# First products of a stage from x times the norm's weights, with the factor per token applied behind them

## The chip, the core and the metric

The kernel runs on one core of a Trainium2 chip, in one launch. The metric is the time of one execution in microseconds (us), as the device counts it, and the median of three such runs stands for the kernel. The core's engines are PE (TensorE, matrix products), DVE (VectorE), ACT (ScalarE), POOL (GpSimd) and SP (SyncE, which here only issues transfers).

## The reference

256 tokens of width 1024 go through a mixer `a`, an MLP, a mixer `c` and an MLP, each with a norm ahead of it and one behind it; then, with 16 more tokens in front (272 columns), through two mixers `ab` and `cd` that have only a norm ahead, and a last norm. All is float32.

```python
def rms_norm(x, g):
    y = x * lax.rsqrt(jnp.mean(x * x, axis=-1, keepdims=True) + EPS)
    return y * g
...
for layer in range(2):                      # mixer_a, then mixer_c
    h = rms_norm(x, norm_mix_pre[layer])
    m = mixer(h, ...)                       # first thing in it: h @ w_in
    x = x + rms_norm(m, norm_mix_post[layer])
    h = rms_norm(x, norm_mlp_pre[layer])
    r = relu(h @ mlp_w1[layer])
    x = x + rms_norm((r * r) @ mlp_w2[layer], norm_mlp_post[layer])
```

A norm is x times g per feature, times one factor per token, 1/rms. So `rms_norm(x, g) @ w` is `(x * g) @ w` with each token's row multiplied by its factor.

## The kernel before

The state x lies transposed (`t.xT`, in the trace `residual`): features on 128 partitions in eight blocks k, tokens along the row. A float32 product is made of three faster ones: each operand is rounded to a `high` part and a `low` remainder, and `multiply` gives high by high, high by low and low by high. One such group of three for a weight tile of 128 x 128 is called a tile here. The weights come by DMA in chunks of 1 MB into a ring of four (SP). ACT casts each half of a chunk (eight tiles) to `weights_high`, DVE subtracts to get `weights_low` (a "split"), and PE multiplies. There is room for four halves; `weights.behind(group)` on ACT and on DVE issues casts and splits up to four halves past the end of that group, and each cast waits until PE is done with the half whose place it takes. Each engine's program is written out by hand and runs strictly in its order, with semaphores between the engines.

Between two stages stands a chain in which every engine waits for another:

- `post_square` (ACT) and `post_pair` (DVE) of the last pair of output blocks, then its product with ones on PE, which sums over features for every token;
- the root on ACT (`root`: Ln, then Exp) and four DVE operations in `newton`;
- `after_branch`: for each pair of blocks a multiplication on DVE (L1140), two additions to x, one on DVE (L1143) and one on POOL (L2337), the square on ACT (L700), the pair's sum on DVE (L1108), and its product with ones;
- root and `newton` again; then for each block k the scaling (`pre_scale`, L1121), the rounding on ACT (`round_h`, L710) and the remainder, on DVE for even k (L1118) and on POOL for odd k (L2331);
- only then the first product of the next stage. `products_together` takes several output tiles at once, block by block of k, so that PE can begin with k = 0.

While it waits, PE runs dummy products (`keep_clock`, L1803). Ahead of `cd` and of the last norm there is no norm behind the mixer, so only the second half of this chain stands there.

## Time and profile before

| what | value |
|---|---|
| three runs | 1308.93, 1308.91, 1303.02 us; median 1308.91 |
| the profiled execution | 1302.3 us, of which the span 1301.0 us |
| PE busy | 1191.5 us, 92% of the span |
| DVE, ACT, POOL busy | 57%, 42%, 5% |
| mean granted clock of PE | 0.928 of full speed |

The profile is of one execution, whose time lies 0.5% below the median. Busy shares are means over all stages. A matmul's end is modelled, so a busy PE also stands for one that works at half its clock or on dummies.

### The profile page before, as it was taken

To read this page: it belongs to the slowest core of one execution; us is meant where nothing else is said; L and a number is where in the kernel's file an instruction comes from. 1 tells how busy PE (TensorE), PEld (TensorE's weight loads), DVE (VectorE), ACT (ScalarE), POOL (GpSimd) and SP (SyncE) were. 2 spreads that over 40 slices of the span, in tenths; PEclk is the share of its full clock that TensorE was granted. 3 is DMA by queue.
4 is the path that set the end of the run, shared out by engine and by line. 5 is a ranking of instruction groups with operands and counts; after the bars stand their busy time and mean duration, and the time that the engine had idled before them with its cause. 6 is when DMAs were issued, how large, how long until landed. Compare 5 with 4: busy or idle time off the path is not lost.

```text
span 1301.0 us, 19727 instructions
## 1 busy us (share of the span) xinstructions
PE 1191.5 (92%) x8234; PEld 1064.5 (82%) x8234; DVE 745.4 (57%) x1325; ACT 543.6 (42%) x946; POOL 63.1 (5%) x75
## 2 busy tenths in 40 slices
PE   8998879999979997897999997998997989899996
PEld 7896669999979995576999997886996688798456
DVE  5487577554567447757755456553467556174324
ACT  4344435444433335643544443342344333045531
POOL 1000010000012000001000001200000100000200
PEclk8998989999989888998999998897799999599899
DMA  7433124545532440022455553221342033043000
GB/s 288 177 129 130 35 96 162 194 170 191 191 129 90 139 160 1 1 99 98 144 183 193 195 181 144 90 95 44 118 155 105 1 129 130 1 152 140 1 1 33
DMA packets 23033, 153.38 MB, mean 118 GB/s; under 512 B 2360, under 2 KB 4552, under 8 KB 5152
## 3 DMA queue, kind: packets, MB, share of 16 engines
q1 hardware_dynamic: 20912, 145.76, 31.4%
q10 hardware_dynamic: 1632, 4.64, 1.0%
q0 software_dynamic: 400, 1.72, 0.4%
q8 instruction: 65, 1.06, 0.3%
q14 instruction: 24, 0.20, 0.0%
HBM read 151.04 MB, written 1.07 MB: 117 GB/s over the span
## 4 chain that ended last, share of the span: by engine, by line
PE 79%; DVE 11%; ACT 6%; issue 2%; DMA 1%; ACTq 0%; POOL 0%; DVEq 0%
PE psum L1775 70%; PE psum L2103 2%; PE psum L2105 2%; ACT weights_high L664 1%; ACT c_prob L762 1%; PE psum L2011 1%; DVE branch_out L1140 1%; DVE squares L1108 1%; DVE weights_low L1066 1%; DVE c_stat L1201 1%; DVE squares L1121 1%; DVE c_raw L1195 1%; DMA params<-params_dram 1%; ACT c_turned L770 1%; PE psum L2177 1%
## 5 line engine op out<-in xcount | busy, mean ns | idle before, releaser
L1066 DVE TENSOR_TENSOR weights_low<-weight_ring,weights_high 128x1024 fp32r<-128x1024 f32 x275 | 335.7, 1224 | 362.5 <-ACT weights_high L664 361.8
L664 ACT CAST weights_high<-weight_ring 128x1024 fp32r<-128x1024 f32 x275 | 287.5, 1048 | 408.8 <-PE psum L1775 397.2
L1775 PE MATMUL psum<-operand_high,weights_high 128*128 128x256 f32 (+1 forms) x1432 | 416.2, 291 | 12.4 <-DVE operand_low L1118 4.7
L1775 PE MATMUL psum<-operand_high,weights_low 128*128 128x256 f32 (+1 forms) x1432 | 410.1, 286 | 0.0
L1775 PE MATMUL psum<-operand_low,weights_high 128*128 128x256 f32 (+1 forms) x1432 | 410.1, 286 | 0.0
L1775 PEld LDWEIGHTS psum<-operand_high,weights_high 128*128 128x128 f32 x1432 | 276.6, 193 | 17.5 <-DVE operand_low L1228 5.7
L1775 PEld LDWEIGHTS psum<-operand_low,weights_high 128*128 128x128 f32 x1432 | 275.5, 192 | 0.8
L1775 PEld LDWEIGHTS psum<-operand_high,weights_low 128*128 128x128 f32 x1432 | 276.2, 193 | 0.0
L1775 PE MATMUL psum<-hidden_high,weights_high 128*128 128x256 f32 x512 | 143.9, 281 | 0.0
L1775 PE MATMUL psum<-hidden_high,weights_low 128*128 128x256 f32 x512 | 143.1, 279 | 0.0
L1775 PE MATMUL psum<-hidden_low,weights_high 128*128 128x256 f32 x512 | 143.1, 279 | 0.0
L1775 PEld LDWEIGHTS psum<-hidden_high,weights_high 128*128 128x128 f32 x512 | 96.3, 188 | 0.1
L1775 PEld LDWEIGHTS psum<-hidden_low,weights_high 128*128 128x128 f32 x512 | 96.2, 188 | 0.1
L1775 PEld LDWEIGHTS psum<-hidden_high,weights_low 128*128 128x128 f32 x512 | 96.2, 188 | 0.0
L1775 PE MATMUL psum<-squares,ones 128*128 128x256 f32 (+1 forms) x120 | 48.3, 516 | 40.7 <-DVE squares L1108 26.4
L1775 PEld LDWEIGHTS psum<-squares,ones 128*128 128x128 f32 x120 | 24.5, 240 | 52.9 <-DVE squares L1108 34.9
L1775 PE MATMUL psum<-weights_high,operand_high 128*128 128x512 f32 (+2 forms) x144 | 53.8, 374 | 0.0
L1775 PE MATMUL psum<-weights_low,operand_high 128*128 128x512 f32 (+2 forms) x144 | 53.4, 371 | 0.0
L1775 PE MATMUL psum<-weights_high,operand_low 128*128 128x512 f32 (+2 forms) x144 | 53.3, 370 | 0.0
L2337 POOL TENSOR_TENSOR residual<-residual,branch_out 128x256 f32<-128x256 f32 x16 | 15.4, 961 | 734.8 <-DVE branch_out L1140 734.8
L1803 PEld LDWEIGHTS psum<-ones 128*128 128x128 f32 x250 | 45.6, 278 | 2.6 <-POOL zero_one L2347 1.0
L1803 PE MATMUL psum<-ones 128*128 128x128 f32 x250 | 45.0, 360 | 1.0 <-POOL zero_one L2347 1.0
(357 smaller groups left out, 1490.1 us busy)
## 6 DMA issues: line engine op xcount, KB each, us to landing
weight_ring<-weights_dram SPq DMA_DIRECT2D x138, 1024.0 KB, 4.8
constants<-constants_dram ACTq DMA_DIRECT2D x1, 2084.0 KB, 8.5
d_bias<-by_distance_dram POOLq DMA_DIRECT2D x1, 1664.0 KB, 8.0
residual<-x_t_dram ACTq DMA_DIRECT2D x2, 512.0 KB, 7.5
out_t<-squares SPq DMA_DIRECT2D x1, 1024.0 KB, 4.6
constants<-constants_dram ACTq DMA_DIRECT2D x1, 1009.0 KB, 9.8
params<-params_dram ACTq DMA_DIRECT2D x1, 347.0 KB, 8.3
identity<-constants_dram ACTq DMA_DIRECT2D x1, 64.0 KB, 7.9
```

Of the source, the lines that this page charges most:

```text
L664: nc.scalar.copy(t.w_high[:, n % SPLITS, :], raw).then_inc(s.weights_rounded, 1)
L762: ins = act.activation(prob[:, i % PROBS, c0:c1], raw[:, i % RAWS, c0:c1], ACT.Exp, bias=stat[:, i % PROBS, n:n + 1], accum_out=stat[:, i ...
L770: act.copy(turned[:, u % TURNED, :], bank(2 + u % 2)[:, 0:3 * P]).then_inc(s.unit_copied, 1)
L1066: nc.vector.tensor_tensor(t.w_low[:, n % SPLITS, :], raw, t.w_high[:, n % SPLITS, :].bitcast(F32), ALU.subtract).then_inc(s.weights_split, 1)
L1108: dve.tensor_tensor(t.sq[:, k, toks], t.sq[:, k, toks], t.sq[:, k + 1, toks], ALU.add).then_inc(s.pre_paired, 1)
L1121: dve.scalar_tensor_tensor(t.sq[:, k, toks], t.xT[:, k, toks], gain[:, k:k + 1], rstd, ALU.mult, ALU.mult).then_inc(s.h_scaled, 1)
L1140: dve.tensor_tensor(t.mT[:, k:k + 2, X1], t.mT[:, k:k + 2, X1], rstd[:, None, :].to_broadcast([P, 2, SEQ]), ALU.mult).then_inc(s.post_scal ...
L1775: return pe.matmul(out, lhs, rhs, start=start, stop=stop, skip_group_check=True)
L1803: pe.matmul(bank(b)[:, 0:P], t.ones[:, :], t.ones[:, :], start=True, stop=True)
L2103: ins = pe.matmul(b[:, cols], vals[0:n, c, DV * h:DV * h + DV], att[0:n, c, h, 0:n], start=True, stop=c == 0)
L2105: ins = pe.matmul(b[:, cols], states[:, c, h // 2], inter[:, h, cols], start=False, stop=True)
L2337: pool.tensor_tensor(t.xT[:, k, X1], t.xT[:, k, X1], t.mT[:, k, X1], ALU.add).then_inc(s.x_pool, 1)
```

## The change

Each stage now begins with products of x times the norm's weights, rounded and split as any operand (`round_first` on ACT, `first_low` on DVE, L1172). They need no sum over features. The norm (squares, pair sums, products with ones, root, `newton`) runs while PE multiplies, its products with ones standing among the tiles (`first_ready`). The factor per token is applied behind the products: in an MLP by the operation that takes the relu out of PSUM, which moves from ACT to DVE (L1255), and the squaring moves from DVE to ACT; in a mixer by the copies out of PSUM (`scaled`, L1231), which all go to DVE.

In an MLP all products use x times the weights. In a mixer only the first group does (`a_cq`; `c_zk`, which is c_z and c_k; `b_first`, which is b_iq, b_ik and g_ba; `r_first`, which is r_q and e_dq). Behind that group `scale_h` (DVE), `round_h` (ACT) and the remainder (DVE) make the normed operand in the same place, and the mixer's other products use it.

Further: both additions to x and all remainders are on DVE, none on POOL; `newton` has three operations, not four; the out and down products of a stage finish in five parts, the last two of one block each; the dummy products ahead of a norm go, save eight behind each branch and 15 at the start; in `c` the group c_v stands ahead of c_hid; in `cd` e_dv stands last and the tanh of e_gc is interleaved with the roots of the heads (`head_root`); the last norm's weights are multiplied in early, and the result leaves in two transfers.

```diff
--- before.py
+++ after.py
@@
-    feature_major(("c_z",), "c_w_in", 0, spans(kv, 4), n_rows=D, together=True)
-    feature_major(("c_k",), "c_w_in", 0, spans(kv + 512, 2) + spans(kv + 1024, 2), n_rows=D, per=2)
+    feature_major(("c_zk",), "c_w_in", 0, spans(kv, 4) + spans(kv + 512, 2) + spans(kv + 1024, 2), n_rows=D, together=True)
+    token_major("c_v", "c_w_in", 0, list(range(kv + 768, kv + 1024)) + list(range(kv + 1280, kv + 1536)), D)
...
+    def round_first(norm, gain, toks, ready, room):
+
+        for k in range(0, KD, 2):
+            for i in (k, k + 1):
+                ready(i)
+                act.activation(t.h_high[:, i, toks], t.xT[:, i, toks], ACT.Copy, scale=gain[:, i:i + 1]).then_inc(s.first_rounded, 1)
+            pre_square(k, toks)
+            room(k)
+        pre_root(norm, toks)
...
         for g in range(2):
+            for m in (2 * g, 2 * g + 1):
+                act.wait_ge(*sig.emptied("r_mean", m))
+                head_square(m, X1)
+            wait_product("e_gc", g)
+            act.activation(t.e_gc[:, 2 * g:2 * g + 2, :], pairs(bank_of("e_gc", g)), ACT.Tanh, scale=0.5).then_inc(s.silu_tanh, 1)
+            for m in (2 * g, 2 * g + 1):
+                head_root("r", GLA_H, m, X1, 0)
...
+    def first_low(norm, i, gain, toks):
+        dve.wait_ge(s.first_rounded, KD * PRE[norm] + i + 1)
+        dve.scalar_tensor_tensor(t.h_low[:, i, toks], t.xT[:, i, toks], gain[:, i:i + 1], t.h_high[:, i, toks].bitcast(F32),
+                                 ALU.mult, ALU.subtract).then_inc(s.first_low, 1)
+
+    def first_lows(norm, gain, toks, add, room):
+
+        for k in range(0, KD, 2):
+            add(k)
+            for i in (k, k + 1):
+                first_low(norm, i, gain, toks)
+            if k:
+                pre_pair(norm, k - 2, toks)
+            room(k)
+        pre_pair(norm, KD - 2, toks)
...
+    def scale_h(norm, gain, toks, *group):
+
+        def low(k):
+            dve.wait_ge(s.h_rounded, KD * MIX[norm] + k + 1)
+            dve.tensor_tensor(t.h_low[:, k, toks], t.sq[:, k, toks], t.h_high[:, k, toks].bitcast(F32),
+                              ALU.subtract).then_inc(s.h_low, 1)
+        for k in range(KD):
+            dve.scalar_tensor_tensor(t.sq[:, k, toks], t.xT[:, k, toks], gain[:, k:k + 1], t.mT[:, 0, toks],
+                                     ALU.mult, ALU.mult).then_inc(s.h_scaled, 1)
+            if k:
+                low(k - 1)
+        low(KD - 1)
...
+        first_lows(norm, gain_pre, X1, add_x, room_beyond(last, FF_STEP))
+        pre_newton(norm, X1)
+        dve.memset(bank(3, 5), 0.0).then_inc(s.banks_zeroed, 1)
...
+                dve.scalar_tensor_tensor(relu[:, half, mine, :], pairs(bank((2 * j + pair) % UP_BANKS)), 0.0, rstd, ALU.max,
+                                         ALU.mult).then_inc(s.up_relued, 1)
...
     def mixer_c():
-        wait_product("c_z")
+        gain = t.param("norm_mix_pre")[:, 8:16]
+        first_lows("c", gain, X1, add_x, room_beyond(("down", 0, FF_STEPS - 1, KD - 1), 8))
+        pre_newton("c", X1)
+        weights.behind("c_zk")
+        scale_h("c", gain, X1)
+        wait_product("c_zk")
...
+    def first_ready(norm, toks, stats):
+
+        def ready(k):
+            for pair, at in enumerate(stats):
+                if at == k:
+                    pre_stats(norm, 2 * pair, toks)
+            pe.wait_ge(s.first_low, KD * PRE[norm] + k + 1)
+        return ready
```

Where the rows of an engine's program move, each row below is one instruction with its line, operation and tiles, in brackets the semaphores that it waits for, and xN where N equal ones follow each other.

DVE, from the end of a branch's norm to the first product of the MLP behind it (`branch_out` holds the branch's output, `residual` is x, `squares` the squares and later the scaled h). Before:

```order
L1140 TENSOR_TENSOR branch_out<-branch_out,squares 128x2x256 [waits dve_order]
L1143 TENSOR_TENSOR residual<-residual,branch_out 128x256 [waits post_scaled]
...
L1108 TENSOR_TENSOR squares<-squares 128x256 [waits pre_squared] x2
L1098 TENSOR_TENSOR branch_out<-branch_out 128x256 [waits pre_root]
...
L1104 SCALAR_TENSOR_TENSOR branch_out<-branch_out 128x256 [waits dve_order]
L1121 SCALAR_TENSOR_TENSOR squares<-residual,params,branch_out 128x256 [waits dve_order]
L1121 SCALAR_TENSOR_TENSOR squares<-residual,params,branch_out 128x256
L1118 TENSOR_TENSOR operand_low<-squares,operand_high 128x256 [waits h_rounded]
```

and in the change:

```order
L1164 SCALAR_TENSOR_TENSOR squares<-squares 128x256 [waits dve_order]
L1220 TENSOR_TENSOR branch_out<-branch_out,squares 128x2x256 [waits dve_order]
L1223 TENSOR_TENSOR residual<-residual,branch_out 128x256 [waits dve_order]
L1223 TENSOR_TENSOR residual<-residual,branch_out 128x256
L1172 SCALAR_TENSOR_TENSOR operand_low<-residual,params,operand_high 128x256 [waits first_rounded] x2
L1125 TENSOR_TENSOR weights_low<-weight_ring,weights_high 128x1024 [waits weights_rounded]
```

The two-row pattern of multiplication and addition goes over all pairs before; then come the root's `newton` and the scaling, and the first `operand_low` is the last of these rows. In the change the first `operand_low` follows the first pair's additions at once, with a weight split behind it, and this pattern repeats for each pair with a pair's sum in it.

DVE in the mixer `c`, from the last weights of its first group to c_hid's first copy. Before:

```order
L1066 TENSOR_TENSOR weights_low<-weight_ring,weights_high 128x1024 [waits weights_rounded] x4
L1329 COPY c_z<-psum 64x2x256 [waits half_done]
...
L1336 TENSOR_TENSOR c_blocks<-c_z,params 64x960 [waits dve_evac]
L1336 TENSOR_TENSOR c_blocks<-c_z,params 64x960 x3
L1066 TENSOR_TENSOR weights_low<-weight_ring,weights_high 128x1024 [waits weights_rounded,c_zeroed]
L1066 TENSOR_TENSOR weights_low<-weight_ring,weights_high 128x1024 [waits weights_rounded]
L1344 COPY c_k<-psum 64x2x256 [waits half_done]
...
L1066 TENSOR_TENSOR weights_low<-weight_ring,weights_high 128x1024 [waits weights_rounded]
L1349 COPY c_hidden<-psum 64x60 [waits half_done]
```

and in the change:

```order
L1164 SCALAR_TENSOR_TENSOR branch_out<-branch_out 128x256 [waits dve_order]
L1125 TENSOR_TENSOR weights_low<-weight_ring,weights_high 128x1024 [waits weights_rounded,pre_rooted]
...
L1198 SCALAR_TENSOR_TENSOR squares<-residual,params,branch_out 128x256 x2
...
L1195 TENSOR_TENSOR operand_low<-squares,operand_high 128x256 [waits h_rounded] x2
L1231 TENSOR_TENSOR c_z<-psum,branch_out 64x2x256 [waits half_done]
L1231 TENSOR_TENSOR c_z<-psum,branch_out 64x2x256 x3
L1435 TENSOR_TENSOR c_blocks<-c_z,params 64x960 [waits dve_evac]
...
L1231 TENSOR_TENSOR c_k<-psum,branch_out 64x2x256 [waits c_zeroed]
L1231 TENSOR_TENSOR c_k<-psum,branch_out 64x2x256 x7
L1125 TENSOR_TENSOR weights_low<-weight_ring,weights_high 128x1024 [waits weights_rounded] x5
L1448 COPY c_hidden<-psum 64x60 [waits half_done]
```

Before, the copies of c_z, the `c_blocks` and the copies of c_k have splits among them. In the change newton's end, two splits, eight scalings with eight remainders, and then all of these copies stand in one run, with the splits that c_hid needs behind it.

ACT at the gates of `cd` (`e_gate_c` and `e_gate_d` are their tanh, `branch_out` and `squares` the heads' roots). Before:

```order
L664 CAST weights_high<-weight_ring 128x1024 [waits half_done,chunk_arrived_0]
L1002 ACT_TABLE_LOAD
L1002 ACTIVATE e_gate_c<-psum 128x512 [waits half_done]
L664 CAST weights_high<-weight_ring 128x1024 [waits half_done,chunk_arrived_0]
...
L1002 ACTIVATE e_gate_d<-psum 128x512 [waits half_done]
L1003 ACT_TABLE_LOAD
L1013 ACTIVATE s_abs<-psum 128x384 [waits s_scored]
```

and in the change:

```order
L1048 ACT_TABLE_LOAD
L1048 ACTIVATE e_gate_c<-psum 128x512 [waits half_done]
L714 ACT_TABLE_LOAD
L714 ACTIVATE branch_out<-psum,zero_one 128x256 [waits norm_summed]
L716 ACT_TABLE_LOAD
L716 ACTIVATE squares<-branch_out 128x256 [waits act_order]
L714 ACT_TABLE_LOAD
...
L920 ACTIVATE squares<-squares 128x256 [waits dve_evac] x2
L679 CAST weights_high<-weight_ring 128x1024 [waits half_done,chunk_arrived_2]
L679 CAST weights_high<-weight_ring 128x1024 [waits half_done,chunk_arrived_3]
L1048 ACTIVATE e_gate_c<-psum 128x512 [waits half_done]
```

Before, one load of an activation table stands ahead of the four tanh and one behind them. In the change the first tanh of e_gc is followed by two heads' roots, in which Ln and Exp have a load each, and the second by two more, so that there are nine loads from the first tanh on until e_gd.

## Rows read from the trace of the kernel before

**Rows 1.** Page: engines' busy time, chain that ended last, costliest DVE group.

```profile
PE 1191.5 (92%) x8234; PEld 1064.5 (82%) x8234; DVE 745.4 (57%) x1325; ACT 543.6 (42%) x946; POOL 63.1 (5%) x75
...
PE 79%; DVE 11%; ACT 6%; issue 2%; DMA 1%; ACTq 0%; POOL 0%; DVEq 0%
...
L1066 DVE TENSOR_TENSOR weights_low<-weight_ring,weights_high 128x1024 fp32r<-128x1024 f32 x275 | 335.7, 1224 | 362.5 <-ACT weights_high L664 361.8
```

**Rows 2.** Busy time by stretch (core 0); first line names the columns.

```profile
core 0: us, PE busy (x) PEld busy (x) DVE busy (x) ACT busy (x) POOL busy (x), PEclk, DMA share, GB/s
173.70:193.90 20.20, 12.04 (x54) 9.52 (x52) 14.87 (x28) 6.64 (x12) 3.91 (x5) 0.75 0.15 53
194.00:300.00 106.00, 106.00 (x901) 106.00 (x902) 63.39 (x67) 51.39 (x63) 3.19 (x4) 1.00 0.50 179
376.00:396.70 20.70, 13.47 (x53) 10.55 (x52) 15.14 (x29) 6.64 (x12) 9.76 (x10) 0.67 0.14 51
798.60:819.10 20.50, 12.29 (x53) 9.35 (x52) 15.34 (x29) 6.81 (x12) 6.26 (x7) 0.75 0.14 52
1061.00:1070.60 9.60, 4.97 (x24) 4.13 (x22) 5.19 (x11) 3.45 (x6) 0.03 (x1) 0.82 0.32 109
1106.00:1132.00 26.00, 22.46 (x105) 18.36 (x106) 5.51 (x19) 1.53 (x4) 0.00 (x0) 0.56 0.00 1
```

**Rows 3.** Timeline, 172 to 195: start, length (us), operation, idle before it.

```profile
174.76 0.59 ACT L713 ACTIVATE squares<-psum 128x512 f32<-128x512 f32 x1
...
176.50 0.70 PE L1775 MATMUL psum<-squares,ones 128*128 128x256 f32 x2 [2.35 <-DVE squares L1128]
...
177.24 0.47 ACT L695 ACTIVATE squares<-psum,zero_one 128x256 f32<-128x256 f32 x1 [1.89 <-PE psum L1775]
...
178.19 0.43 DVE L1098 TENSOR_TENSOR squares<-squares 128x256 f32<-128x256 f32 x1 [0.96 <-ACT squares L697]
...
180.03 0.69 DVE L1140 TENSOR_TENSOR branch_out<-branch_out,squares 128x512 f32<-128x512 f32 x1
...
193.87 0.39 PE L1775 MATMUL psum<-operand_high,weights_high 128*128 128x256 f32 x1 [1.29 <-DVE operand_low L1118]
```

**Rows 4.** Timeline at the program's start, the same columns.

```profile
10.15 0.23 DVE L1731 COPY residual<-params 128x128 f32<-128x128 f32 x1 [10.15 <-DMA params<-params_dram]
...
18.82 0.39 PE L1775 MATMUL psum<-operand_high,weights_high 128*128 128x256 f32 x1 [0.82 <-DVE operand_low L1118]
...
20.30 1.35 DVE L1121 SCALAR_TENSOR_TENSOR squares<-residual,params,branch_out 128x256 f32<-128x256 f32 x2
...
25.97 0.39 PE L1775 MATMUL psum<-operand_high,weights_high 128*128 128x256 f32 x1 [1.24 <-DVE weights_low L1066]
```

**Rows 5.** Groups by line: count, busy us, mean ns, idle before.

```profile
L1157 DVE MEMSET psum<- 128x2048 f32 x2 | 3.5, 1765 | 0.9 <-issue 0.9
...
L1336 DVE TENSOR_TENSOR c_blocks<-c_z,params 64x960 f32<-64x960 f32 x4 | 4.6, 1151 | 0.1
```

**Rows 6.** Timeline of TensorE: first c_hid, first b_dist, first g_q product.

```profile
419.49 0.40 PE L2011 MATMUL psum<-c_blocks,weights_high 128*64 128x60 f32 x2
...
839.60 1.98 PE L2124 MATMUL psum<-constants,params 32*8 32x272 f32 x4
...
849.60 0.43 PE L1775 MATMUL psum<-operand_high,weights_high 128*128 128x272 f32 x1
```

**Rows 7.** Timeline of ACT at the tanh of e_gc.

```profile
1184.51 1.28 ACT L1002 ACT_TABLE_LOAD   x1
1185.81 0.60 ACT L1002 ACTIVATE e_gate_c<-psum 128x512 f32<-128x512 f32 x1
```

**Rows 8.** Timeline at the program's end.

```profile
1287.63 0.69 DVE L1434 TENSOR_TENSOR residual<-psum,residual 128x512 f32<-128x512 f32 x1 [4.28 <-PE psum L1775]
...
1293.03 3.26 DVE L1121 SCALAR_TENSOR_TENSOR squares<-residual,params,branch_out 128x256 f32<-128x256 f32 x8
1296.31 0.63 SPq L645 DMA_DIRECT2D out_t<-squares  x1
```

More of the change, by code:

```diff
@@ L725, in out_project, with x_added, room_beyond @@
-    def out_project(n, banks):
-        for pair in range(KD // 2):
-            wait_product("out", n, pair)
-            post_square(pair, bank(banks[pair]))
-    def mlp(layer, following, toks):
+    def x_added(norm):
+        def ready(k):
+            act.wait_ge(s.x_added, KD * POST[norm] + k + 1)
+        return ready
+    def room_beyond(group, per):
+        return lambda k: weights.beyond(group, per * k)
+    def out_project(norm, n):
+        for m in range(KD):
+            if m < KD - 1:
+                weights.behind("out", n, m)
+            if m in PART_OF:
+                act.wait_ge(*sig.product("out", n, m))
+                post_square(PARTS[PART_OF[m]], bank(OUT_BANKS[PART_OF[m]]))
+        post_root(norm)
@@ L731, in mlp @@
+    def mlp(layer, gain, before, last):
         hidden, relu, high, _ = t.mlp[layer]
-        base = 2 * FF_STEPS * layer
+        base, norm = 2 * FF_STEPS * layer, "mlp" + str(layer)
+        round_first(norm, gain, X1, x_added(before), room_beyond(last, FF_STEP))
         def up(j):
@@ L822, in mixer_a @@
         causal_units(0, A_UNITS, t.a_units, head_out)
-        out_project(0, (6, 7, 0, 1))
-        after_branch("a", "mlp0", X1)
+        out_project("a", 0)
     def mixer_c():
-        weights.behind("c_z")
-        for g in range(2):
-            weights.behind("c_k", g)
+        round_first("c", t.param("norm_mix_pre")[:, 8:16], X1, x_added("mlp0"), room_beyond(("down", 0, FF_STEPS - 1, KD - 1), 8))
+        weights.behind("c_zk")
+        round_h("c", X1, "c_zk")
+        wait_product("c_v")
+        for i in range(2):
+            emptied(act.copy(t.c_val[:, i, :], bank_of("c_v", i)), "c_v", i)
         for which in "kv":
@@ new lines, in post_part, with post_newton @@
+    def post_part(norm, n, b, gain):
+        dve.wait_ge(s.post_squared, len(PARTS) * POST[norm] + n + 1)
+        k = PARTS[n][0]
+        if len(PARTS[n]) == 2:
+            dve.tensor_tensor(t.sq[:, k, X1], t.sq[:, k, X1], t.sq[:, k + 1, X1], ALU.add).then_inc(s.post_paired, 1)
+        for m in PARTS[n]:
+            own.step(dve.tensor_scalar(t.mT[:, m, X1], b[:, (m - k) * SEQ:(m - k + 1) * SEQ], gain[:, m:m + 1], None, ALU.mult))
+    def post_newton(norm):
+        dve.wait_ge(s.post_root, POST[norm] + 1)
+        own.step(newton(bank(POST_BANK[norm])[:, 0:SEQ], D, t.sq[:, KD - 2, X1], t.sq[:, KD - 1, X1]))
+        own.after()
@@ L1146, in after_branch, with room_beyond @@
-        pre_pair(following, KD - 2, toks)
-        pre_scale(following, gain, toks)
-    def out_project(norm, n, banks, gain):
-        for pair in range(KD // 2):
-            wait_product("out", n, pair)
-            post_pair(norm, pair, bank(banks[pair]), gain)
-    def mlp(layer, gain, following, gain_following, toks):
+        for i in (k, k + 1):
+            dve.tensor_tensor(t.xT[:, i, X1], t.xT[:, i, X1], t.mT[:, i, X1], ALU.add).then_inc(s.x_added, 1)
+    def room_beyond(group, per):
+        return lambda k: weights.beyond(group, per * k)
@@ new lines, in scaled, with out_project, mlp @@
+    def scaled(dst, src, rows, n):
+        rstd = t.mT[rows, 0, X1]
+        return dve.tensor_tensor(dst, src, rstd if n is None else rstd[:, None, :].to_broadcast([rows.stop - rows.start, n, SEQ]), ALU.mult)
+    def out_project(norm, n, gain):
+        for m in range(KD):
+            if m < KD - 1:
+                weights.behind("out", n, m)
+            if m in PART_OF:
+                post_part(norm, PART_OF[m], bank(OUT_BANKS[PART_OF[m]]), gain)
+        post_newton(norm)
+    def mlp(layer, gain_pre, gain, before, last):
@@ L1172, in mlp @@
             up(j + 1)
[L1173 to L1178 removed]
+            for m in range(KD):
+                weights.behind("down", layer, j, m)
+        for m in range(KD):
+            if m < KD - 2:
+                weights.behind("down", layer, FF_STEPS - 1, m)
+            if m in PART_OF:
+                post_part(norm, PART_OF[m], bank(DOWN_BANKS[PART_OF[m]]), gain)
+        post_newton(norm)
     def causal_units(first, units, bufs, bias, slope, gate, low):
@@ L1363, in mixer_c @@
                         .to_broadcast([64, NSA_G, NSA_R, N_CMP])).then_inc(s.c_hid_out, 1)
-        weights.behind("c_v")
         weights.behind("c_gates")
```

600 lines of the change are left out of this document (306 added, 294 removed).

## The prediction

> **What bounds the kernel now.** I read the page first. PE is busy for 92% of the span and carries 79% of the chain that ended last, DVE is busy for 57% [rows 1]. Then the busy time by stretch: in the middle of an MLP PE works without a pause, 901 matmuls in 106.0 us at full clock, or 0.353 us for a tile's three [rows 2]. Between two stages it stands still: from the last product of `a` (173.7) to the first of the MLP (193.9) 20.2 us pass, from the first MLP to `c` 20.7, from the second to `ab` 20.5, and what PE shows as busy there is mostly dummies; the gap behind `c` is like these. Ahead of `cd` it is 9.6 [rows 2]. So about 81 us lie in the four long gaps, 9.6 in the short one, 8.7 at the start, between the landing of the parameters and the first product [rows 4], and 13.4 at the end, from the last addition to x (1287.63 [rows 8]) on. Then I read the timeline of one gap for its durations [rows 3]: everything in it is one engine waiting for another, so here durations add up.
>
> **The gap that is left.** From the last product the first of the next stage now needs: the square of a single block (some 0.46, the 512 columns took 0.59), its product with ones and the way to ACT 0.74 (176.50 to 177.24), Ln and Exp 0.95 (177.24 to 178.19), newton 1.38 (three steps of 0.46, where four took 1.84, from 178.19 to 180.03), the multiplication 0.69, an addition 0.42, the rounding 0.42, the remainder 0.47 with the way to the product (the last three by the 0.43 of DVE's operation on 256 columns) [rows 3]. With the waits between them that is 5.8 us, 14.5 less than before. This isn't the gain, since the products now arrive at the pace of DVE and ACT, no longer all at once.
>
> **MLPs.** For each pair of blocks DVE has a multiplication (0.69), two additions, two remainders and a pair's sum (five of 0.42) and a split (1.23 [rows 1]): 4.0 us. PE has eight tiles (2.8) and a product with ones (0.6): 3.4. So DVE sets the pace. The last pair's products begin at 5.8 + 3 x 4.0 = 17.9 us behind the previous stage's end, and the group ends at 21.3. Before it was 20.2 + 32 x 0.353 = 31.5. That is 10.2 earlier. What is late next: the factor. The relu of the first bank waits for root (1.7), newton (1.4), a clearing of 2560 columns (2.2, where 2048 took 1.77 [rows 5]), a split and itself (0.7), so to about 28.4; PE, with one pair of products (5.6) into the third bank, is there at 27.0. I take 1.5 for it: **8.7 us less in each MLP**, with bounds of 6 (the clearing and a second split fall into the wait) and 10. Squaring moves to ACT and the relu to DVE, 16 of 0.69 each; they lie beside PE's 1.0 busy share as the splits do.
>
> **`a`.** PE can begin when two blocks are rounded and split and the first weights split, about 13.9, against 18.82; the stall of 1.24 before 25.97 goes too [rows 4]. But 48 tiles and four products with ones end near 33 against 37 before. Then DVE first does newton and four splits (4.6, to make room for them is what `behind("a_cq")` asks) before the first scaling, and the normed operand comes at its pace: two scalings took 1.35 with what stood between them [rows 4], and with all remainders on DVE I take 0.9 a block. So a_ckv begins near 39.5 and ends near 48, against 42.5 before. Some of this may be taken up by a later wait for the squares of the inner norm. **5 us more**, bounds 2 and 7.
>
> **`c`.** 64 tiles at 5.6 + 0.6 a pair (DVE needs 5.2): from 5.8 to 30.6. c_v can't begin before the first normed block, some 4 us later, and lasts 11.3. Meanwhile DVE scales (7.2 or more), copies c_z (four of 0.69), makes c_blocks (4.6 [rows 5]), copies c_k (eight of 0.69) and only then splits the weights for c_hid, which therefore begins about 54.3 behind the end of the MLP. Before, c_hid began at 419.49 [rows 6], 43.5 behind it [rows 2], but had c_v (11.3) still to come: 54.8. **No change**, between 5 less (if the blocks are done sooner) and 3 more: the whole 14.5 is spent in a new wait of PE of about 8 us ahead of c_hid.
>
> **`ab`.** 48 tiles of 272 columns (0.353 x 272 / 256 = 0.375) at 5.1 a pair: from 5.9 to 28. Then splits, scaling and remainders pace the tiny products of b_iw, to about 38 behind the end, 836.7; b_dist began at 839.60 before. From there to the first product of g_q were 10.0 us [rows 6]; g_ba's eight tiles (3.0, more at the lower clock) are no longer in it. So g_q begins near 841.5, **8 us less**, bounds 3 and 10; about 10 us of it PE waits.
>
> **`cd`.** The first product starts 1.1 behind the end, not 9.6. r_first ends at 20.3; then r_k waits 4 for newton and splits, is paced for 8 and r_v begins near 1097, 11 later than before; but e_dq's 32 tiles (11.3) are done by then. Even. Then the tables: Ln and Exp load one each, eight more. A load takes 1.28, and the next operation began 1.30 behind its start [rows 7]. Behind the first e_gc, ACT has tanh (1.9), two roots with four loads (7.0) and the next squares (0.9), while PE has two sums of heads and 16 tiles (1.2 and 5.7): PE waits 3 to 4, and once more about 1. With e_dv's end 0.6 earlier and the even part between 0.3 and 2.4 better: **2.5 us more**, bounds 9 more (all eight loads shown) and 3 less.
>
> The Trainium skill (ScalarE: Activation LUTs, What ACT_TABLE_LOAD costs) gives about 1283 ns for the load and 1380 ns of drain besides, at each switch to another set. The trace agrees with the first and shows none of the second; by that page the `cd` term would be some 12 us worse.
>
> **End.** The last weights are multiplied in early. The chain is now square, sum, root, newton as above and four operations of 512 columns in place of eight scalings (3.26 [rows 8]), with the first half sent on its way earlier: the last transfer is issued some 2 us earlier and has half the size of one that took 4.6 (1296.31 to the end). **3 us less**, bounds 1 and 4.
>
> **Sum.** +5 - 8.7 + 0 - 8.7 - 8 + 2.5 - 3 = -20.9. The profiled execution took 1302.3, so 1281.4 of the same kind. The median shown is 1308.91, 0.5% above it, and one of three runs was 1303.02; another such difference would give up to 1288. I take 1284. The bounds of the terms, summed all the same way, give 3 more and 40 less.
>
> **Rivals.**
>
> *DVE's rebuild costs more in the mixers.* If rounding on ACT and the remainder don't overlap with the next scaling, a block takes 1.3, not 0.9: 3.4 us more in each of four mixers, about 14, and 7 are left: 1295 to 1302. For it: a chain of DVE, ACT, DVE at each block. Against: two scalings with a remainder between them took 1.35 [rows 4].
>
> *More is kept.* If a later wait in `a` takes up its loss and DVE's order in `c` lets c_hid begin 5 sooner, 10 us more are gained: 1265 to 1275. For it: in `c` the pace of DVE was added up with no overlap. Against: the order of DVE is strict.
>
> *Loads cost twice.* If each switch of a table holds ACT for twice its 1.28, the wait at the gates of `cd` grows by nine times that, 11.5: about 1295. Against it stands the load with work at once behind it [rows 7]. By the Trainium skill's section on what ACT_TABLE_LOAD costs, this is what happens.
>
> *Slower: PE at half clock through the paced groups.* Six first groups have 272 tiles (48, 32, 64, 32, 48, 48). Where PE worked with pauses between 1106 and 1132 it was granted 0.56 on average, and 0.75 in the gaps [rows 2]; 0.5 is 1.2 GHz, and a tile then takes twice 0.353. All at 1.2 GHz would cost 96, less some 20 hidden under DVE's pace: about 1360. It decides once more than a quarter of these tiles run so. Against: they follow each other with pauses of well under 1 us, and across the 1.24 at 25.97 the clock stayed full. A few us of half clock behind each gap are likely, and hidden by the pace.
>
> **How the numbers follow.** I give the forecast 0.56, the rebuild 0.17, more kept 0.13, the loads 0.05, the half clock 0.09. About 0.5% (6.5 us) is what a measurement of this kernel can tell from no change. Faster by more: 0.56 + 0.13 + 0.05 + a quarter of the rebuild = 0.78; slower: the half clock, 0.09; the rest, 0.13, is the same. The range leaves out 0.09 above and a little on both sides: from 1264 (more is kept) to 1307 (the rebuild at its worst, with the median's difference). The forecast's own range is 1275 to 1292.
>
> **What would show it.** Right: the gap ahead of each MLP is about 6 us and up(0) ends 21 behind the branch; up(1) waits 1 to 2 us in its second pair; PE waits some 4 behind a_cq, 8 ahead of c_hid and 10 ahead of g_q; nine loads of 1.28 at e_gc with a wait of PE of 3 to 4. Wrong: a granted clock of 0.5 through up(0) or c_zk; pairs of up(0) that take more than 4.5; a round of scaling over 1 us a block; operations of DVE longer than before, now that all additions stand there.

## The result, and the profile of the changed kernel

Over 19 runs of each, the changed kernel took 1311.98 us (median, 1307.56 to 1322.42) and the kernel before 1304.76 us (1298.40 to 1311.22): 1.0065 of the time before, 95% interval 1.0042 to 1.0088. It is slower, by about 0.65%, where 1284 us had been forecast, in a range from 1264 to 1307. The profiled execution is one of the longest, 1322.4 us; a second profile of the same kernel (the first experiment) is of one of 1310 us, and differences between the two are not differences between the kernels.

The page of the profiled execution, with the lines that answer to [rows 1]:

```profile
span 1321.1 us, 19517 instructions
...
PE 1187.9 (90%) x8088; PEld 1060.5 (80%) x8088; DVE 742.5 (56%) x1358; ACT 570.9 (43%) x993; POOL 27.5 (2%) x35
...
PE 75%; DVE 13%; ACT 9%; issue 2%; DMA 1%; ACTq 0%; DVEq 0%
```

DVE and ACT carry 22% of the chain that ended last, where it was 17%: PE waits for them in more places. The busy time by stretch shows the gap, the first products and the rest of the first MLP, the gap ahead of `c` (the first and the fourth line answer to the first and third of [rows 2]), the pause ahead of b_iw, b_iw, the pause at the gates of `cd`, and the last attention part of `cd`:

```profile
core 0: us, PE busy (x) PEld busy (x) DVE busy (x) ACT busy (x) POOL busy (x), PEclk, DMA share, GB/s
179.90:185.70 5.80, 2.50 (x19) 2.24 (x18) 3.73 (x9) 2.33 (x6) 0.00 (x0) 1.00 0.42 167
185.70:217.00 31.30, 27.19 (x201) 25.99 (x201) 21.88 (x35) 14.65 (x23) 0.00 (x0) 0.95 0.19 68
217.00:378.70 161.70, 160.74 (x1352) 159.94 (x1352) 92.43 (x96) 77.59 (x90) 0.00 (x0) 1.00 0.54 193
378.70:384.50 5.80, 2.51 (x19) 2.27 (x19) 3.78 (x9) 2.38 (x6) 1.09 (x2) 1.00 0.21 85
831.30:841.10 9.80, 0.00 (x0) 0.00 (x0) 9.56 (x22) 4.38 (x9) 0.00 (x0) 0.70 0.35 118
841.10:851.50 10.40, 10.36 (x49) 10.37 (x50) 1.84 (x5) 0.00 (x0) 0.00 (x0) 0.50 0.01 2
1180.30:1185.80 5.50, 1.60 (x6) 1.26 (x5) 3.46 (x9) 5.44 (x9) 0.00 (x0) 0.78 0.00 0
1219.20:1285.20 66.00, 60.54 (x240) 32.08 (x240) 17.70 (x38) 30.56 (x73) 10.02 (x10) 0.84 0.00 0
```

The gap of 20.2 us has become 5.8, as forecast. What follows is longer than it was. Laid side by side, from the last product of one stage to the last of the next (us, read from the products of the timelines; the last column is the second profile of the changed kernel less the kernel before):

| stage | before | changed, profiled | changed, second profile | forecast | second less before |
|---|---|---|---|---|---|
| a, from the start | 173.7 | 179.9 | 182.0 | +5 | +8.3 |
| first MLP | 202.3 | 198.8 | 198.6 | -8.7 | -3.7 |
| c | 220.7 | 226.0 | 223.6 | 0 | +2.9 |
| second MLP | 201.9 | 198.8 | 198.3 | -8.7 | -3.6 |
| ab | 262.4 | 265.7 | 264.0 | -8 | +1.6 |
| cd | 226.6 | 242.1 | 232.6 | +2.5 | +6.0 |
| end | 13.4 | 9.8 | 9.7 | -3 | -3.7 |

Each column is one execution. Over all profiled executions below that leave a stage as changed, `a` took 177.1 to 182.0 us and `cd` 232.6 to 242.2, so the last column gives one value of a range for these two; the MLPs (198.2 to 198.9) and the end hardly move.

The view of PE's waits names the new ones (engine and line waited for; us in total, how often, the longest):

```profile
PE psum L1903 <- DVE operand_low L1172: 14.2, 8, 2.9
PE psum L1903 <- DVE operand_low L1195: 14.0, 3, 6.2
PE psum L1903 <- DVE b_gate_a L1543: 9.9, 1, 9.9
PE psum L1903 <- DVE weights_low L1125: 7.8, 3, 7.1
PE psum L2158 <- DVE weights_low L1125: 6.4, 1, 6.4
...
PE psum L1903 <- ACT squares L920: 3.9, 1, 3.9
```

In this order: the first operands; the rebuilt operands of a_ckv (6.2), c_v and r_k; b_iw; splits (7.1 of it ahead of the program's first product); c_hid's splits; the gates. Only b_iw's wait is for something that the forecast didn't have: not its operand, but copies of b_iq out of PSUM (`b_gate_a` is where they go).

### The profile page after: what moved, and what is told of

It reads as the page before. It is cut to its first block, busy times and chain, and to the rows that moved or that the text cites. A ratio compares the mean times of both kernels' runs of the same rounds, so it can differ in the third digit from the quotient of the medians.

```text
span 1321.1 us, 19517 instructions
## 1 busy us (share of the span) xinstructions
PE 1187.9 (90%) x8088; PEld 1060.5 (80%) x8088; DVE 742.5 (56%) x1358; ACT 570.9 (43%) x993; POOL 27.5 (2%) x35
## 4 chain that ended last, share of the span: by engine, by line
PE 75%; DVE 13%; ACT 9%; issue 2%; DMA 1%; ACTq 0%; DVEq 0%
PE psum L1903 66%; DVE weights_low L1125 3%; ACT weights_high L679 2%; PE psum L2248 2%; PE psum L2250 1%; ACT c_prob L809 1%; PE psum L2158 1%; ACT operand_high L731 1%; DVE c_raw L1287 1%; DVE c_stat L1293 1%; DMA params<-params_dram 1%; ACT c_turned L817 1%; DVE branch_out L1220 1%; PE psum L2320 1%; PE psum L2278 1%
## 5 line engine op out<-in xcount | busy, mean ns | idle before, releaser
L1903 PE MATMUL psum<-operand_high,weights_high 128*128 128x256 f32 (+1 forms) x1432 | 428.9, 300 | 42.0 <-DVE operand_low L1172 14.2
L1903 PE MATMUL psum<-operand_low,weights_high 128*128 128x256 f32 (+1 forms) x1432 | 414.9, 290 | 0.0
L1903 PE MATMUL psum<-operand_high,weights_low 128*128 128x256 f32 (+1 forms) x1432 | 414.7, 290 | 0.0
L1903 PEld LDWEIGHTS psum<-operand_low,weights_high 128*128 128x128 f32 x1432 | 281.4, 197 | 1.6
L1903 PEld LDWEIGHTS psum<-operand_high,weights_low 128*128 128x128 f32 x1432 | 281.4, 197 | 0.0
L1903 PE MATMUL psum<-squares,ones 128*128 128x256 f32 (+1 forms) x130 | 41.5, 414 | 14.7 <-ACT squares L837 4.9
L783 ACT ACTIVATE hidden<-relu 128x512 f32<-128x512 f32 x32 | 20.2, 633 | 66.4 <-DVE relu L1255 66.4
L1258 DVE TENSOR_TENSOR hidden_low<-hidden,hidden_high 128x512 fp32r<-128x512 f32 x32 | 22.2, 693 | 43.9 <-ACT hidden_high L787 43.9
L1903 PEld LDWEIGHTS psum<-weights_high,operand_high 128*128 128x128 f32 x144 | 31.1, 216 | 19.1 <-DVE b_gate_a L1543 10.1
L809 ACT ACTIVATE c_prob<-c_raw,c_stat 128x128 f32<-128x128 f32 x64 | 28.6, 447 | 37.0 <-DVE c_stat L1293 36.9
```

Source lines behind the costliest of these rows:

```text
L783: act.activation(hidden[:, half, mine, :], relu[:, half, mine, :], ACT.Square).then_inc(s.hidden_squared, 1)
L809: ins = act.activation(prob[:, i % PROBS, c0:c1], raw[:, i % RAWS, c0:c1], ACT.Exp, bias=stat[:, i % PROBS, n:n + 1], accum_out=stat[:, i ...
L1258: dve.tensor_tensor(low[:, half, mine, :], hidden[:, half, mine, :], high[:, half, mine, :].bitcast(F32), ALU.subtract).then_inc(s.hidden_ ...
L1903: return pe.matmul(out, lhs, rhs, start=start, stop=stop, skip_group_check=True)
```

## The experiments

Two theories stood against each other at first. W: the pauses that the change moves from the gaps into the stages take the gain back, each at its place. K: the time goes with PE's granted clock (0.928 before, 0.913 here), whatever waits there are.

**The changed kernel again.** No edit.

> The changed kernel once more, unaltered, for a second profile beside the first (1321.1 us of span, clock 0.913). Theory W (new waits): the waits stand in the same places with the same lengths whatever the execution: 9.9 us ahead of b_iw, some 7 us in all at the gates of cd, a_gc ends near 64, and a shorter execution differs only in how long PE is granted half its clock in the attention parts of c and cd. Theory K (clock alone): in an execution with the clock of before (0.928) the time is that of before, 1301 or less; the waits don't matter.

It took 1310.4 us (1307.9 to 1317.84), ratio 1.0058, interval 1.0031 to 1.0085. The waits that W names are the same to 0.1 us (9.9 for b_iw, 6.5 for c_hid, 6.2 the longest for a rebuilt operand). It is 12.3 us shorter than the first profile, and the same work in the last attention part of `cd` shows where half of that lies, here against 66.00 us at 0.84 above:

```profile
1214.50:1274.50 60.00, 56.26 (x241) 30.38 (x241) 17.62 (x38) 30.55 (x73) 10.01 (x10) 0.91 0.00 1
```

So executions of one kernel differ with the clock: 27 of the change go from 1322.4 us at a mean granted clock of 0.913 to 1307.6 at 0.925. K itself is not settled by this run. No execution of the change had the 0.928 that K speaks of; the highest is 0.925. At the same mean clock the two kernels can't be told apart: at 0.923 the kernel before took 1310.55 and 1312.05 us and the change 1310.11, at 0.925 the kernel before took 1305.40 to 1309.72 and the change 1307.56 to 1307.63. So the 7 us by which the medians differ may be the clock's; that the waits take back the gain that was forecast is for the runs below to show. Differences of some 3 to 6 us between stages with such attention parts tell nothing from here on, and the runs below are read by their stretches first.

**The first operand alone undone in the mixers.** The condition `NORMED` holds for the four mixers, so that their first groups use the normed operand:

```diff
+                if norm not in NORMED:
+                    act.activation(t.h_high[:, i, toks], t.xT[:, i, toks], ACT.Copy, scale=gain[:, i:i + 1]).then_inc(s.first_rounded, 1)
...
+        if name in NORMED:
+            return dve.tensor_copy(dst, src)
```

> The change undone in the four mixers only: their first products use the normed operand again, behind root, newton, scaling, rounding and remainder, with ten dummy products in the gap; the two MLPs, the finer parts of the out and down products, the order of the groups and the gates of cd stay as changed. Theory W: a gives back 5 to 6 us, c about 1, ab 3 to 4, cd 2 to 4, so 11 to 15 us less than the change, a ratio to the kernel before of about 0.995. Theory K: the gaps of 20 us come back with their half clock, so no gain over the change: ratio 1.00 to 1.01.

1314.09 us (1313.25 to 1315.52), ratio 1.0079, interval 1.0057 to 1.0100: not a microsecond given back, against W's expectation. Part of it is the edit's own: in `a` it casts and splits four halves ahead of the scaling, and PE begins at 25.97. But `c` from its first product to its first attention product still takes 96.1 us, against 105.2 in the change and 88.9 before, although nothing is rebuilt; c_hid and b_iw still wait:

```profile
433.41 0.44 PE L2202 MATMUL psum<-c_blocks,weights_high 128*64 128x60 f32 x2 [5.83 <-DVE weights_low L1145]
...
838.64 0.35 PE L1940 MATMUL psum<-weights_high,operand_high 128*128 128x8 f32 x1 [3.19 <-DVE b_gate_a L1575]
```

W needs another form. Counted from the stage's first product, c_hid came 39.7 us behind it, against 49.2 in the change and 34.1 before (22.8 and the 11.3 of c_v, which stood behind it then); b_dist came at 31.8, against 42.1 and 20.5. So the first operand of the change costs some 10 us in each of the two stages, in the pace of the first products and in the rebuilding, and these 10 us are what its shorter gap saves (5.8 and 5.9, where it is 16.1 and 16.4 here). What is left above the kernel before is, in `ab`, g_ba's eight tiles, which stand in the first group now (3.0), the pause of 3.2 and b_iw at half clock (5.0). In `c` it is the wide group's: c_z's copies, `c_blocks` and c_k's copies come all at its end, where before those of c_z and the blocks were done while PE worked on c_k. In this run DVE waits for casts ahead of c_z's copies, and they begin 25.1 us behind the first product; before (the last row) it was 13.9:

```profile
417.66 1.23 DVE L1145 TENSOR_TENSOR weights_low<-weight_ring,weights_high 128x1024 fp32r<-128x1024 f32 x1 [1.65 <-ACT weights_high L682]
418.81 2.80 DVE L1255 COPY c_z<-psum 64x512 f32<-64x512 f32 x4
...
410.51 0.68 DVE L1329 COPY c_z<-psum 64x512 f32<-64x512 f32 x1
```

**The gates of cd.** One line more behind each tanh of e_gc:

```diff
             act.activation(t.e_gc[:, 2 * g:2 * g + 2, :], pairs(bank_of("e_gc", g)), ACT.Tanh, scale=0.5).then_inc(s.silu_tanh, 1)
+            act.preload_act_table_set("natural_log_exp_and_others")
```

> The change with one line more: behind each tanh of e_gc the table that holds both Ln and Exp is loaded, so that the two roots of that group need one load, not four; ten loads from the gates on become six. Theory W: the waits of PE at the gates of cd shrink from 7 us to about 2, so 4 to 5 us less than the change. Theory K: no change, PE has its full clock there.

1310.45 us (1302.74 to 1316.38), ratio 1.0049, interval 1.0025 to 1.0072. In the medians that can't be told from the change. At the same mean clock it can: 1302.74 and 1303.80 us at 0.924, where the change took 1307.83 to 1311.13. In the stretch it can too: from the end of r's linear attention to the first score of the next took 60.8 us, against 66.4 and 65.8. K's reason was wrong, since PE did not have its full clock there in the change. Behind the wait it worked at half clock, into e_gd:

```profile
1183.30:1190.10 6.80, 5.84 (x23) 5.47 (x24) 4.57 (x7) 6.73 (x11) 0.00 (x0) 0.50 0.29 102
```

In the timeline of this run one load now serves both roots, and the next sum of heads follows its product at once, where PE had waited 3.9:

```profile
1176.43 1.28 ACT L1049 ACT_TABLE_LOAD   x1
1177.72 0.47 ACT L714 ACTIVATE branch_out<-psum,zero_one 128x256 f32<-128x256 f32 x1
1178.23 0.42 ACT L716 ACTIVATE squares<-branch_out 128x256 f32<-128x256 f32 x1
...
1179.82 1.13 PE L1904 MATMUL psum<-squares,ones 128*128 128x256 f32 x4
```

**The banks of b_iw.** Two of the four copies of b_iq ahead of the scaling:

```diff
+        wait_product("b_first")
+        for m in range(2):
+            emptied(dve.tensor_tensor(t.b_ga[:, m, :], bank_of("b_iq", m)[:, 0:TT], rstd, ALU.mult), "b_iq", m)
         scale_h("ab", gain, T2)
```

> The change with two of the copies of b_iq out of PSUM ahead of the scaling, so that the banks that b_iw waits for are free before its operand comes. Theory W: b_iw begins 4 to 5 us sooner, and with a pause of 5 us, not 10, in front of it loses less to the half clock: 5 to 9 us less than the change. Theory K, in its weak form: b_iw begins sooner but PE is at half clock anyway; 4 us less at most.

1313.1 us (1310.48 to 1315.95), ratio 1.0072, interval 1.0049 to 1.0094. PE's pause ahead of b_iw fell from 9.9 to 4.9 us and is now one for the operand:

```profile
831.97 0.35 PE L1905 MATMUL psum<-weights_high,operand_high 128*128 128x8 f32 x1 [4.88 <-DVE operand_low L1195]
```

From the first product of `ab` to b_dist 37.5 us passed, not 42.1 or 42.5, and the stage took 261.2, not 265.7 or 264.0. The bank is what held b_iw. b_iw itself still took 10.4 us at half clock, as the weak form of K had it: W's shorter pause came, but not the full clock that it hoped for. In the whole time nothing of it is seen.

**Dummies in that pause.**

```diff
+        keep_clock(6, 40)
         project_tokens("b_iw", hk, (META, META + P), 8, wait_h("ab"))
```

> The change with 40 dummy products in the pause of 9.9 us ahead of b_iw. Theory K (clock): b_iw's 48 small products took 10.4 us there against 5.4 before, since PE had stood still; with the dummies PE is granted its full clock and b_iw takes 5.4 to 7, so b_dist comes 3 to 5 us sooner. Theory W alone (the wait counts, not the clock): b_iw still ends when its operand and banks allow, and b_dist comes at the same time or later.

1312.59 us (1303.31 to 1319.66), ratio 1.0059, interval 1.0030 to 1.0088. b_iw took 6.5 us, not 10.4, and b_dist came 3.8 us sooner behind the stage's start (44.1, not 47.9). K holds here: behind the pause of 9.9 us the clock was a term of its own. How much of it is the pause's is not one number: over all profiled executions b_iw took 10.3 to 10.4 us behind a pause of 3.2 to 9.9 us (eight of them), and 5.4, 6.3 and 8.1 in the three with the mixers as before and no pause ahead of it.

**The mixers as before.** Their groups, order, copies and gates are those of the kernel before; from the change remain the MLPs, the end, the finer parts of the out products, and the additions and `newton` as changed. In the plan of groups, for `c`:

```diff
-    feature_major(("c_zk",), "c_w_in", 0, spans(kv, 4) + spans(kv + 512, 2) + spans(kv + 1024, 2), n_rows=D, together=True)
-    token_major("c_v", "c_w_in", 0, list(range(kv + 768, kv + 1024)) + list(range(kv + 1280, kv + 1536)), D)
+    feature_major(("c_z",), "c_w_in", 0, spans(kv, 4), n_rows=D, together=True)
+    feature_major(("c_k",), "c_w_in", 0, spans(kv + 512, 2) + spans(kv + 1024, 2), n_rows=D, per=2)
```

> The mixers wholly as before the change (normed operand for all products, the groups, their order, the copies out of PSUM and the gates of cd as before; only root, newton and the additions to x as in the change), the two MLPs and the end as changed. In the run with only the first operand undone the waits of c and ab stayed, so the groups themselves were the cause there. Theory G (groups: what DVE must empty behind a wide first group, and the order behind it): a, c, ab and cd take no longer than before, the MLPs keep 3.6 us less each and the end 3.6, and the gaps ahead of c and ab stay 4 shorter: 15 to 20 us less than before, ratio about 0.986. Theory R (the rebuilding of the normed operand is the cause, or the clock): no better than the run with the operand alone undone, ratio 1.00 to 1.01.

1289.13 us (1285.12 to 1292.59), ratio 0.9872, interval 0.9832 to 0.9912, close to what G expected (0.986). The gaps ahead of `c` and `ab`, `c` from its first product to c_hid without a pause, and b_iw, which here follows the products ahead of it with no pause and still took 8.1 us, as the clock fell to half within it:

```profile
372.80:389.00 16.20, 10.85 (x48) 8.62 (x47) 11.38 (x27) 5.49 (x11) 5.90 (x5) 0.68 0.07 31
389.00:411.80 22.80, 22.80 (x194) 22.70 (x193) 19.33 (x28) 10.54 (x14) 0.00 (x0) 1.00 0.27 93
788.30:804.80 16.50, 10.00 (x48) 7.43 (x47) 11.58 (x27) 5.65 (x11) 2.40 (x2) 0.79 0.00 0
819.96:828.07 8.11, 8.11 (x51) 8.09 (x50) 2.00 (x3) 1.05 (x1) 0.00 (x0) 0.64 0.35 131
```

The stages took 174.2, 198.7, 217.3, 198.2, 262.2, 227.8 and 9.7: against before the two MLPs, `c` and the end are 3.6, 3.7, 3.4 and 3.7 shorter; `a`, `ab` and `cd` are within 1.2. So the mixers' part of the change costs some 21 us (1289.1 against 1310.4 and 1312.0), and its MLPs and end gain. This run undoes the first operand, the groups, their order and the gates together; it doesn't tell one from another.

**Two edits in the MLPs.** ACT casts ahead of the squares (in `c` and `ab` too), and the last sums of the down product stand behind its last tile:

```diff
-            pre_square(k, toks)
-            room(k)
+            if norm == "a" or k == KD - 2:
+                pre_square(k, toks)
+                room(k)
+            else:
+                room(k)
+                pre_square(k, toks)
...
         down(FF_STEPS - 1)
+        post_stats(norm, 4)
+        post_stats(norm, KD - 2)
```

> The change with two edits in the MLPs. ACT casts the next weights ahead of the squares (in c and ab too), so that DVE doesn't wait 0.6 to 1.0 us a pair for them; and in the last down product the sums over blocks 4 to 6 stand behind the last tile, not among the tiles. If the pace of DVE with that wait is what makes up(0) long, a pair takes 4.1 us, not 4.7, and from the first product to down(0) 29.5 us, not 31.3; if PE's wait for the sums makes the end long, the part from down(0) on takes 160.3, not 161.6. Together 3 us less for each MLP. If instead ACT's round trip sets the pace, the pair stays at 4.7.

1302.42 us (1299.14 to 1310.95), ratio 0.998, interval 0.9956 to 1.0003. From the first product to down(0) 30.4 and 29.7 us in the two MLPs (31.3 and 31.9 in the profiled change), from there to the end 159.6 and 159.0 (161.7 and 161.1). Pairs followed each other by 4.2, 4.8 and 4.2 us in the first MLP, where DVE still waited up to 0.7 for a cast, and by 4.2 throughout in the second, where 4.1 was expected. So the pace is DVE's with that wait; the first edit gave 0.9 and 1.6 to 2.2 us, and the second 2.1, where 1.8 and 1.3 were expected.

**The splits of a.** Three of four done while DVE waits for the root:

```diff
         first_lows("a", gain, X1, lambda k: None, room)
+        weights.upto(9)
```

> The change with three of the four splits ahead of the scaling in a moved into the time in which DVE waits for the root (9 us idle there). If these splits are what delays a_ckv, it begins 3.5 us sooner and so does everything in a behind it. If the scaling's round trip with ACT sets it, less than 1.

1315.19 us (1303.7 to 1318.9), ratio 1.006, interval 1.0031 to 1.0090. PE's wait ahead of a_ckv fell from 6.2 to 3.8 us, by 2.4 where 3.5 were expected, since DVE then waited 0.9 for the fourth cast. Nothing of 2.4 us can be told from the time.

**All four mends** (gates, banks, MLPs, `a`) in the change:

> The change with all four mends: the table for the gates, the two early copies of b_iq, the casts and sums of the MLPs, the early splits of a. If each wait lies on the path by itself: -5, -4.5, -6, -3.5, together 19 us less than the change, a ratio of about 0.991 to the kernel before. If PE's clock takes back what waits give, the ratio stays above 1.00.

1292.28 us (1290.41 to 1301.51), ratio 0.9911, interval 0.9878 to 0.9945, as expected of waits that each lie on the path: 18 to 20 us less than the change. It is not the clock: at 0.923 and 0.924 it took 1292.38 and 1292.18 us, and the change 1307.83 to 1311.13. Against the second profile of the change the two MLPs are 5.5 us shorter, `cd` 4.7, `ab` 3.2 and `a` 1.5. What the banks and `a`'s splits did not show in the time by themselves, the four together do.

**The mixers as before, with the MLPs' two edits.** Both edits are shown above.

> The mixers as before the change, as in the run that did so, and the two edits in the MLPs (casts ahead of squares, the sums behind the last tile). In the change these edits took 1 to 1.6 us between the first product of an MLP and down(0) and 2 us behind it. If that holds here too, 5 to 6 us less than the run with the mixers as before: about 1283, ratio about 0.983. If they only move a wait, 1289 and 0.987.

1279.52 us (1278.22 to 1281.54), ratio 0.9804, interval 0.9782 to 0.9827: some 9.6 us less than without the edits, where 5 to 6 were expected, and 25 us less than the kernel before. The MLPs give 5.6 of it (198.7 to 196.0 in the first, 198.2 to 195.3 in the second, in the two profiles); `a`, which the edits don't touch, was 3.7 shorter in this execution. Of that, 2.6 are the twelve sums of its inner norm, which took 2.86 us here at full clock and 5.49 in the run without the edits at 0.50. The gap behind `a` and the two stretches of the first MLP:

```profile
170.50:176.30 5.80, 2.50 (x19) 2.26 (x19) 3.77 (x9) 2.37 (x6) 0.00 (x0) 1.00 0.41 170
176.30:206.80 30.50, 26.90 (x200) 25.87 (x201) 21.82 (x35) 14.77 (x23) 0.00 (x0) 0.94 0.21 70
206.80:366.40 159.60, 159.57 (x1349) 159.32 (x1350) 91.78 (x95) 77.60 (x89) 0.00 (x0) 1.00 0.54 192
```

## Why the prediction was wrong, by its own steps

**The gap that is left** was right: 5.8 us ahead of both MLPs and `c`, 5.9 ahead of `ab`, 1.15 ahead of `cd`. The end was right too (9.7 us where 13.4 had been). The error lies in what comes behind the gaps, and in one direction. By the second profile it is 28.7 us: 10.1 in the two MLPs, 9.6 in `ab`, 3.5 in `cd`, 3.3 in `a` and 2.9 in `c`, less 0.7 at the end. Three steps failed: the pace of a pair of blocks, the bank that b_iw waits for, and the half clock behind PE's new pauses, for which it had no term (half clock behind the gaps it called "likely, and hidden by the pace").

**The MLPs' term was mis-sized**, 8.7 forecast and 3.6 measured each. The step "for each pair of blocks DVE has ... 4.0 us" added up DVE's own operations. A pair took 4.7, which is beyond the 4.5 that the prediction had named as a sign of being wrong, because DVE waits for ACT twice in it: for the rounding and, behind two roundings and a square, for the cast that it splits. The timeline of the changed kernel, of ACT and DVE for one pair:

```profile
189.36 0.91 ACT L731 ACTIVATE operand_high<-residual,params 128x256 fp32r<-128x256 f32 x2 [2.35 <-DVE residual L1223]
189.90 0.88 DVE L1172 SCALAR_TENSOR_TENSOR operand_low<-residual,params,operand_high 128x256 fp32r<-128x256 f32 x2 [0.24 <-ACT operand_high L731]
190.17 0.61 ACT L719 ACTIVATE squares<-residual 128x512 f32<-128x512 f32 x1
190.69 1.04 ACT L679 CAST weights_high<-weight_ring 128x1024 fp32r<-128x1024 f32 x1
...
191.76 1.23 DVE L1125 TENSOR_TENSOR weights_low<-weight_ring,weights_high 128x1024 fp32r<-128x1024 f32 x1 [0.64 <-ACT weights_high L679]
...
194.63 0.89 DVE L1172 SCALAR_TENSOR_TENSOR operand_low<-residual,params,operand_high 128x256 fp32r<-128x256 f32 x2 [0.24 <-ACT operand_high L731]
```

From the first product to down(0) 31.3 us passed, not 28.3. Of these 3.0 of the missing 5.1, 2.1 are the pace (the last pair began 20.0 behind the branch, not 17.9); for the other 0.9 no run tells the cause, and the wait for the relu was about as forecast (1.3, not 1.5). The other 2.2 had no step at all: the sums among the last tiles of the down product, which PE stops for. The run with the two edits gave back the second part wholly, and 0.9 to 2.2 of the first.

**`ab` failed at the bank and at the clock**, the largest miss of one stage: 8 us less were forecast, 1.6 to 3.3 more measured. "Then splits, scaling and remainders pace the tiny products of b_iw" left out the bank. b_iw's two banks are b_iq's, and b_iq's copies stand on DVE behind the whole rebuilding. These rows show the last splits before it, the copies and b_iw's first product, and the last row the half clock from the pause on, through b_iw and 11 us beyond it:

```profile
831.49 2.36 DVE L1125 TENSOR_TENSOR weights_low<-weight_ring,weights_high 128x1024 fp32r<-128x1024 f32 x2
...
840.26 1.48 DVE L1543 TENSOR_TENSOR b_gate_a<-psum,branch_out 128x272 f32<-128x272 f32 x4
...
841.14 0.35 PE L1903 MATMUL psum<-weights_high,operand_high 128*128 128x8 f32 x1 [9.88 <-DVE b_gate_a L1543]
...
835.20:862.50 27.30, 21.36 (x83) 18.18 (x84) 14.52 (x34) 6.30 (x12) 1.73 (x2) 0.50 0.09 35
```

b_dist came 47.9 behind the end of the MLP, not 38: 5 of these 10 are the bank (the run with early copies), and the half clock of b_iw is most of the rest: 10.4 against 5.4 before. The dummies gave back 3.8 of that. With no pause b_iw took 5.4 to 8.1 from one execution to another, so 2 to 5 us are the pause's. The prediction knew of "about 10 us of it PE waits" and gave the pause no price.

**`c`**: c_hid came 55.0 behind the end of the MLP, forecast 54.3. The mechanism was right: the sum had the rebuilding and the copies both. The run with the first operand undone shows their shares, some 10 us for the one and 5.6 (39.7 against 34.1) for the wide group that holds c_z's copies back. The finer parts of the out product (24.6, not 23.8) and 1.2 to 1.6 us between c_hid and the attention were no step.

**`a`**: a_ckv was forecast to end near 48, with a wait of some 4 us ahead of it, and ended at 49 to 50, behind a wait of 6.2. Of the 8.3 in the second profile the rest is the out product's 0.8 and the inner norm, whose twelve sums take 2.86 us at full clock and 5.49 at half, from one execution to another (4.54 in the profile of the kernel before). Between executions that ran these sums alike, `a` took 6.2 to 7.8 us more with the changed mixers than with those of before, out product included.

**`cd`**: r_v began 35 us behind the stage's start, forecast 36. The gates cost 6.5, forecast 4 to 5. The wait of 3.9 was as forecast; the rest is no wait but the half clock behind it, 0.7 in the next sums of heads and 1.9 in e_gd (13.5 us, not the 11.6 of the run with the table loaded), which no term had. The Trainium skill (ScalarE: Activation LUTs, Table sets: the hidden batching unit) says that Ln and then Exp need a single load, as one set holds both; the changed kernel loaded for each of the two, eight times, and did as the page says only once that set had been loaded by name. By that page the term would have been smaller than forecast; the trace shows two loads a root.

**The rivals.** "DVE's rebuild costs more" was not it: a block took 0.73 to 0.77 us, less than the 0.9 taken. "Loads cost twice" was not it. "Half clock through the paced groups" was not it: 0.95 of full clock from the first product to down(0), and 0.83 to 1.00 in the six first groups. The clock did matter behind the pauses of PE, where no rival had put it. All rivals on the far side were single mechanisms; the miss was six terms that each came out 3 to 10 us worse. Those of `ab` and the MLPs lay beyond their bounds, those of `a` and `cd` in some executions, and the sum (7.8 more) lay beyond all bounds taken the same way (3 more).

**What stays open**: of the 1.2 to 1.6 us between c_hid and the attention of `c`, and of what is left in `cd` beside the gates, no run tells the cause. Why one execution loses 3 to 6 us of clock in the attention parts and another doesn't, and whether the change makes that more frequent (its highest mean clock is 0.925, the kernel before reached 0.933), isn't explained either.

## What to carry to other kernels

When work that filled a gap is moved behind the first products, the gap's end is easy to forecast; the pace behind it is set by the round trip between the two engines that feed PE, with each wait between them, not by the longer one's own operations. A first group made wider to cover that work also gathers its copies out of PSUM at one place: look at which bank and which operand the next group needs, and at what stands ahead of that copy on its engine. An operand that has to be rebuilt behind the first group can cost what the gap saved (here 10 us against 10). Where PE is left standing, the products behind it are to be priced at the lower clock too; times of executions are to be compared at the same granted clock; and an edit may pay in one stage (here the MLPs, where nothing has to be rebuilt) and cost in its like.

## What the runs showed of the hardware

b_iw's 48 products of 8 columns took 5.4 us before and 10.4 us at a granted clock of 0.50, 1.2 GHz, behind a pause of 9.9 us; behind one of 4.9 us, and one of 3.2, they also took 10.4; with 9.1 us of dummies in the pause they took 6.5, at first at full clock. With no pause and the mixers as before they took 8.1 at a mean of 0.64 in one execution and 6.3 at 0.85 in another. Twelve sums of 256 columns at the inner norm of `a` took 2.86 us at 1.00 and 5.49 at 0.50. The same attention products of `cd` took 60.0 us at 0.91 and 66.0 at 0.84 in two executions of one kernel. A load of an activation table took 1.28 us in every place, with the next operation 1.29 to 1.30 behind its start where that waited for nothing else.
